# Low halves of one more activation block stored instead of recomputed, with a reordered queue around the down projection

## What was changed

- One more block of each chunk's activations (the fourth, a22) is stored split, in `a_pair`, instead of raw in `a_keep`; the split is one copy and one subtraction of 1024 columns instead of 512. In each late step the split load becomes four blocks in one piece (1024 KB instead of 512 KB), the raw load one block instead of two, and the splitting on the chip 512 columns instead of 1024. P2 now takes its activations from the split load, so this load waits until P2 of step s - 2 is done, no longer P7.
- P5 and P6 swap PSUM banks in the down projection, and the waits of their first entries with them.
- `turn_a(NCH, 1)`, the transposition of the last chunk, stands after entry 1 instead of entry 2.
- In the loop of chunks, VectorE's `middle_y` and `middle_zw` stand one entry later, ScalarE's `split_sums` and `keep_sums` one entry earlier.
- VectorE makes the low part of the last entry's weights before the first four takes instead of behind them, `block_lo` stands behind the weight sums, and the scaling of one row block comes ahead of the last takes.
- The last step's loads are no longer split around the pair load, and each row block of the output is stored by one DMA of 1 MB instead of two of 512 KB.

```diff
--- before.py
+++ after.py
@@ -227,7 +227,7 @@
 
         sA = at("sA", [P, 2, S], F32, 17024)
         vg_hi = at("vg_hi", [P, 2, S], F32R, 21120)
-        a1_lo = at("a1_lo", [P, S], F32R, mix + 12 * S * 4)
+        a1_lo = at("a1_lo", [P, 2, S], F32R, mix + 12 * S * 4)
         s1_lo = at("s1_lo", [P, S], F32R, mix + 14 * S * 4)
         s3_lo = at("s3_lo", [P, S], F32R, 17024 + S * 4)
         sB = at("sB", [P, S], F32, mix + 28 * S * 4)
@@ -360,12 +360,12 @@
         DOWN = [x for s in range(STEPS) for x in down_order(s)]
...
-        PAIR_E = [max(e for e, x in enumerate(DOWN) if x[0] == s and x[1] in ("P1", "P5", "P7")) + 1
+        PAIR_E = [max(e for e, x in enumerate(DOWN) if x[0] == s and x[1] in ("P1", "P5", "P7", "P2")) + 1
                   for s in range(STEPS)]
-        DBANK = [{"P1": 0, "P5": 2, "P6": 4, "P4": 6, "P7": 0, "P2": 4, "P3": 2},
-                 {"P1": 6, "P5": 0, "P6": 4, "P4": 2, "P7": 6, "P2": 4, "P3": 0}]
+        DBANK = [{"P1": 0, "P5": 4, "P6": 2, "P4": 6, "P7": 0, "P2": 2, "P3": 4},
+                 {"P1": 6, "P5": 0, "P6": 2, "P4": 4, "P7": 6, "P2": 2, "P3": 0}]
         D_RAW = {"P1": 0, "P5": 1, "P6": 2, "P4": 3, "P7": 0, "P3": 1, "P2": 2}
-        D_BLK = {"P1": 0, "P5": 1, "P6": 2, "P4": 3, "P7": 0, "P2": 2, "P3": 3}
+        D_BLK = {"P1": 0, "P5": 1, "P6": 2, "P4": 3, "P7": 0, "P2": 1, "P3": 2}
...
-                part = slice(5, 7) if late else slice(2, 4)
-                sp.dma_start(d_raw[s % 2][:], a_keep[j * P:(j + 1) * P, part, :])\
+                part = slice(6, 7) if late else slice(2, 4)
+                sp.dma_start(d_raw[s % 2][:, 0:part.stop - part.start, :], a_keep[j * P:(j + 1) * P, part, :])\
                     .then_inc(da_ld[s % 2], 16)
 
             def down_pairs(s):
 
                 n, late, j = down_step(s)
                 sp.wait_ge(u_used, 28 * NU - 9 + 6 * s if s < 2 else E0 + PAIR_E[s - 2])
-                blocks = slice(4, 8, 2) if late else slice(0, 4)
-                sp.dma_start(d_hl[s % 2][:, 0:4:late + 1, :].bitcast(F32), a_pair[j * P:(j + 1) * P, blocks, :])\
+                sp.dma_start(d_hl[s % 2][:, 0:4, :].bitcast(F32), a_pair[j * P:(j + 1) * P, 4 * late:4 * late + 4, :])\
                     .then_inc(dp_ld[s % 2], 16)
...
-                if s < STEPS - 1:
-                    down_loads(s)
-                    down_pairs(s)
-                else:
-                    down_loads(s, (0, 1))
-                    down_pairs(s)
-                    down_loads(s, (2,))
+                down_loads(s)
+                down_pairs(s)
...
-                    part = slice(half * 2 * S, (half + 1) * 2 * S)
                     sp.wait_ge(y_ok[half], n + 1)
-                    sp.dma_start(out[0, tb * P:(tb + 1) * P, part], x2[:, tb, part]).then_inc(y_out, 16)
-            sp.wait_ge(y_out, 32 * TB)
+                sp.dma_start(out[0, tb * P:(tb + 1) * P, :], x2[:, tb, :]).then_inc(y_out, 16)
+            sp.wait_ge(y_out, 16 * TB)
...
-                    A(vg_hi[:, 0, :], pairs[:, 0, :], ACT.Copy).then_inc(sh_ok, 1)
-                    act.dma_start(a_keep[rows, 5, :], pairs[:, 1, :]).then_inc(at_st[0], 16)
+                    A(vg_hi[:].rearrange("p b t -> p (b t)"), stT[0][:].rearrange("p q t -> p (q t)"), ACT.Copy).then_inc(sh_ok, 1)
                     act.wait_ge(sh_ok, 3 * u - 1)
-                    act.dma_start(a_pair[rows, 0, :], vg_hi[:, 0, :].bitcast(F32)).then_inc(ah_st, 16)
+                    act.dma_start(a_pair[rows, 0:6:5, :], vg_hi[:].bitcast(F32)).then_inc(ah_st, 16)
...
-                act.dma_start(a_pair[rows, 2, :], a1_lo[:].bitcast(F32)).then_inc(at_st[0], 16)
+                act.dma_start(a_pair[rows, 2:8:5, :], a1_lo[:].bitcast(F32)).then_inc(at_st[0], 16)
...
+                            split_sums(u, rows)
                         if e == 14:
                             keep_low_a1(u, rows)
-                            split_sums(u, rows)
+                            keep_sums(u, rows)
                         if e == 15:
-                            keep_sums(u, rows)
                             keep_lows(u, rows)
...
-                A(d_hl[s % 2][:, 4:6, :], d_raw[s % 2][:], ACT.Copy).then_inc(dah_ok, 1)
+                count = 1 if late else 2
+                A(d_hl[s % 2][:, 4:4 + count, :], d_raw[s % 2][:, 0:count, :], ACT.Copy).then_inc(dah_ok, 1)
...
             scaled_out(0, 2)
+            square(0, 2, 9, 12)
             scaled_out(1, 3)
-            square(0, 2, 9, 12)
...
-                V_.tensor_tensor(a1_lo[:], stT[0][:, 0:2, :].rearrange("p k t -> p (k t)"), vg_hi[:, 0, :].bitcast(F32),
-                                 ALU.subtract).then_inc(sl_ok, 1)
+                V_.tensor_tensor(a1_lo[:].rearrange("p b t -> p (b t)"), stT[0][:].rearrange("p q t -> p (q t)"),
+                                 vg_hi[:].bitcast(F32).rearrange("p b t -> p (b t)"), ALU.subtract).then_inc(sl_ok, 1)
...
-                        if e == 17:
-                            middle_y(u)
...
                         if e == 17:
+                            middle_y(u)
+                        if e == 18:
                             middle_zw(u)
...
+                count = 1 if down_step(s)[1] else 2
                 dve.wait_ge(dah_ok, s + 1)
-                V_.tensor_tensor(d_hl[s % 2][:, 6:8, :], d_raw[s % 2][:], d_hl[s % 2][:, 4:6, :].bitcast(F32),
-                                 ALU.subtract).then_inc(dal_ok, 1)
+                V_.tensor_tensor(d_hl[s % 2][:, 6:6 + count, :], d_raw[s % 2][:, 0:count, :],
+                                 d_hl[s % 2][:, 4:4 + count, :].bitcast(F32), ALU.subtract).then_inc(dal_ok, 1)
...
-                if e == len(DOWN) - 1:
-                    dve.wait_ge(pre_ok, 14)
-                    take(0, 0, 1)
-                    take(1, 0, 2)
-                    take(0, 1, 3)
-                    final_mean(2, 2)
-                    take(1, 1, 4)
                 down_lo(e)
                 if e == 2:
                     sum_up(NCH)
@@ -2122,9 +2108,6 @@
                     join_high(NCH)
                 if e == 4:
                     join_low(NCH)
-                for s in range(2, STEPS):
-                    if e == END_E[s - 2] + 4:
-                        block_lo(s)
...
+                for s in range(2, STEPS):
+                    if e == END_E[s - 2] + 4:
+                        block_lo(s)
                 for i in range(4):
                     if e == FIRST_E[2 * NCH + 2 + 2 * i]:
                         join_late(i)
                     if e == FIRST_E[2 * NCH + 10 + i]:
                         gain(i)
-            final_mean(3, 4)
+            dve.wait_ge(pre_ok, 14)
+            take(0, 0, 1)
+            take(1, 0, 2)
+            take(0, 1, 3)
+            final_mean(2, 2)
+            take(1, 1, 4)
             dve.wait_ge(x_ld[0], 16 + 64)
             scaled_out(0, 2)
             take(2, 0, 5)
+            final_mean(3, 4)
             take(2, 1, 6)
+            scaled_out(1, 3)
             take(3, 0, 7)
             take(3, 1, 8)
-            scaled_out(1, 3)
             final_mean(0, 7)
...
-                    pe.wait_ge(*{(0, "P1"): (end_ok, 6 * NCH - 10), (0, "P5"): (end_ok, 6 * NCH - 8),
-                                 (0, "P6"): (end_ok, 6 * NCH - 6), (0, "P4"): (tr_sb, 4 * NCH),
+                    pe.wait_ge(*{(0, "P1"): (end_ok, 6 * NCH - 10), (0, "P5"): (end_ok, 6 * NCH - 6),
+                                 (0, "P6"): (end_ok, 6 * NCH - 8), (0, "P4"): (tr_sb, 4 * NCH),
...
-                if e == 2:
+                if e == 1:
                     turn_a(NCH, 1)
                 if e == 3:
                     turn_a(NCH, 0)
```

More of the change, by code:

```diff
@@ L557, in chunk_kept @@
             def chunk_kept(c):
-                sp.wait_ge(at_st[0], 32 * (c + 1))
+                sp.wait_ge(at_st[0], 16 * (c + 1))
                 sp.wait_ge(at_st[1], 32 * (c + 1))
@@ L562, in chunk_kept, with down_loads @@
                 sp.wait_ge(ah_st, H0 + 32 * (c + 1))
-            def down_loads(s, which=range(4)):
+            def down_loads(s):
                 n, late, j = down_step(s)
@@ L574, in down_loads @@
                                                 ((lower, near), (lower, far), (upper, far), (upper, near))):
-                    if i not in which:
-                        continue
                     sp.dma_start(DRAW[s % 2][i].rearrange("p (k c) -> p k c", k=2),
@@ L1162, in block_hi @@
             def block_hi(s):
+                late = down_step(s)[1]
                 act.wait_ge(da_ld[s % 2], 16 * (s // 2 + 1))
@@ L1239, in _ @@
                 if e == 9:
-                    keep_low_a1(NCH, slice(NU * P, NCH * P))
                     split_sums(NCH, slice(NU * P, NCH * P))
                 if e == 10:
+                    keep_low_a1(NCH, slice(NU * P, NCH * P))
                     keep_sums(NCH, slice(NU * P, NCH * P))
@@ L1927, in middle_y @@
                 dve.wait_ge(u_used, 28 * u - 28 + 15)
```

(4 more changed lines are left out.)

## The computation

```python
def swiglu(h, w_gate, w_up, w_down):
    return (jax.nn.silu(h @ w_gate) * (h @ w_up)) @ w_down

h = rmsnorm(x, g_norm2[l]) * (1.0 + sc2) + sh2
x = x + gt2 * swiglu(h, w_gate[l], w_up[l], w_down[l])
return rmsnorm(x, g_final)
```

## The kernel as it stood

| | before |
|---|---|
| time, median of 3 runs | 2273.19 us (2272.28 to 2274.43) |
| the profiled execution, its own time | 2273.19 us |
| span of its profile | 2271.2 us |
| TensorE matmul (PE) busy | 2196.9 us, 97% |
| TensorE weight load (PEld) busy | 1816.6 us, 80% |
| VectorE (DVE) busy | 1739.1 us, 77% |
| ScalarE (ACT) busy | 955.4 us, 42% |
| device memory read / written | 430.45 MB / 37.23 MB |

### Profiler output for the unedited kernel

How to read it: one execution, slowest core, us unless ns; L and a number is a source line. 1 busy time by engine, 2 the same in 40 slices (tenths; PEclk the granted TensorE clock), 3 DMA queues, 4 the chain that set the end, 5 groups by cost and what they waited for, 6 DMA issues and landing times. The chain is left out here.

```text
span 2271.2 us, 27713 instructions
## 1 busy us (share of the span) xinstructions
PE 2196.9 (97%) x10118; PEld 1816.6 (80%) x10118; DVE 1739.1 (77%) x2024; ACT 955.4 (42%) x1230; POOL 208.7 (9%) x74
## 2 busy tenths in 40 slices
PE   5999999999999999998999999999999999999996
PEld 5878878888887788787888888888888878888875
DVE  5968667475667657667888888988888889789987
ACT  4333232323246312544444444444444544565544
POOL 0001424343320011100000000000000000000000
PEclk7999999999999999999999999999999999999998
DMA  9943444444442568225444454454454689989885
GB/s 361 380 141 128 160 156 149 148 148 159 175 148 93 213 252 309 97 60 191 166 159 166 167 177 170 154 178 171 167 175 169 227 321 395 330 310 373 319 279 220
DMA packets 225866, 468.95 MB, mean 206 GB/s; under 512 B 17504, under 2 KB 62832, under 8 KB 213744
## 3 DMA queue, kind: packets, MB, share of 16 engines
q1 hardware_dynamic: 206640, 434.29, 53.6%
q10 hardware_dynamic: 19136, 33.44, 4.2%
HBM read 430.45 MB, written 37.23 MB: 206 GB/s over the span
## 5 line engine op out<-in xcount | busy, mean ns | idle before, releaser
L1062 ACT ACTIVATE whi<-wraw 128x1024 fp32r<-128x1024 f32 x200 | 209.4, 1058 | 251.7 <-DVE wraw L1857 149.5
L1838 DVE TENSOR_TENSOR wlo<-wraw,whi 128x1024 fp32r<-128x1024 f32 x200 | 239.9, 1220 | 66.4 <-ACT whi L1062 66.4
L2175 PE MATMUL ps<-h_hi,whi 128*128 128x512 f32 x680 | 271.7, 399 | 0.0
L2177 PE MATMUL ps<-h_hi,wlo 128*128 128x512 f32 x680 | 267.0, 393 | 0.0
L2176 PE MATMUL ps<-h_lo,whi 128*128 128x512 f32 x680 | 266.6, 392 | 0.0
L2175 PE MATMUL ps<-whi,d_hl 128*128 128x512 f32 x616 | 242.7, 394 | 8.8 <-DVE wlo L1987 3.2
L2175 PE MATMUL ps<-whi,sk_hi 128*128 128x512 f32 x640 | 250.9, 392 | 0.0
L2177 PE MATMUL ps<-whi,sk_lo 128*128 128x512 f32 x640 | 249.4, 390 | 0.0
L2176 PE MATMUL ps<-wlo,sk_hi 128*128 128x512 f32 x640 | 249.4, 390 | 0.0
L2176 PE MATMUL ps<-wlo,d_hl 128*128 128x512 f32 x616 | 241.1, 391 | 0.0
L2177 PE MATMUL ps<-whi,d_hl 128*128 128x512 f32 x616 | 241.0, 391 | 0.0
(11 more groups left out here) (360 smaller groups left out, 4123.0 us busy)
## 6 DMA issues: line engine op xcount, KB each, us to landing
araw<-in_w_ada SPq DMA_DIRECT2D x64, 1024.0 KB, 6.3
wraw<-in_w_gate SPq DMA_DIRECT2D x88, 512.0 KB, 3.7
wraw<-in_w_up SPq DMA_DIRECT2D x88, 512.0 KB, 4.6
wraw<-in_w_down SPq DMA_DIRECT2D x88, 512.0 KB, 6.6
wraw<-in_w_in SPq DMA_DIRECT2D x38, 1024.0 KB, 5.1
d_raw<-a_keep SPq DMA_DIRECT2D x44, 512.0 KB, 7.7
acc<-in_w_down SPq DMA_DIRECT2D x44, 512.0 KB, 7.8
d_hl<-a_pair SPq DMA_DIRECT2D x22, 1024.0 KB, 10.8
```

The source lines that it names most:

```text
L1062: A(EHI[e % 4], src, ACT.Copy).then_inc(uhi_ok, 1)
L1838: V_.tensor_tensor(ELO[e % 4], src, EHI[e % 4].bitcast(F32), ALU.subtract).then_inc(ulo_ok, 1)
L2175: pe.matmul(o, w_hi, m_hi, start=first, stop=False)
L2177: return pe.matmul(o, w_lo, m_hi, start=False, stop=last)
```

## Timing with the edit

Change in run time: +1.7%.

The changed kernel takes 2311.8 us (median of 4 runs, 2308.22 to 2318.21) against 2273.09 us before: a ratio of 1.0173, with a 95% interval of 1.0149 to 1.0197. It is slower by 38.7 us. The span of its profile is 2311.5 us; TensorE is busy for 2211.5 us (96%), VectorE for 1734.9 us (75%), ScalarE for 953.0 us (41%).

The account below looks back on a forecast made before the run. TensorE was taken to bound the kernel wherever the change acts, up to the last 15 us. The terms -2 + 1 + 0.5 + 0.8, near +0.3 us, gave 2273.6 us, range 2269.5 to 2280.

Parts of the forecast that it names:

- A slower kernel: Whole kernel: slower by over 0.2%, chance 0.23; within 0.2% had 0.62 and faster by over 0.2% had 0.15.
- The step that failed: Loop of chunks: TensorE waits for nothing, so the wider splits and moved middle sums stay hidden; no time was added.
- The waits of the late steps for `block_lo`: Down projection, second half: three waits of P2 for a split block, 2.4 us, go; about 2 us taken off.
- The start of the down projection: First entries: a 0.8 us wait becomes 3.8, mostly replacing a later 2.6; +0.5 us, perhaps +1 more, summed as +1.
- The late loads of 1 MB: Late steps: 256 KB more per 8.2 us, load issued 2.7 us later, still about 11 us ahead; 0 to +1 us.
- the way to 2283 us: Late steps: the 1 MB split load lands after its use, 20 steps lose 0.5 us each; no chance of its own.
- The wait of 3.2 us: Tail: taken as TensorE's wait for the last low part, off the path of VectorE, which works without gap from 2247.
- The tail: End of the kernel: last squares no longer hidden, +0.3 us; last loads and coarser stores, about 0.5; together +0.8 us.

## Review

### Why the prediction was wrong

The prediction of 2273.6 us, with a range up to 2280, missed by 38 us. A slower kernel had been given a chance of 0.23, but for another reason than the one that came.

**The step that failed.** The prediction said that in the loop of chunks TensorE waits for nothing, so the wider splits there and the moved middle sums stay hidden. From the absence of waits it took that there was room for any move, and did not read how much room. The sum that entry 17 of a pass needs (`middle_zw`) ended at 1159.07 us and the matmul started at 1160.12: 1.05 us to spare. The change delays the sum by 3.7 us in a pass, so TensorE waits ten times, 1.3 us in the first pass and 2.6 us in the nine others.

**The main cause.** Two moves in the loop, made worse by the wider split. `split_sums`, one entry earlier, makes ScalarE stand idle (3.46 us in the pass shown) for VectorE's low part of a1 ahead of the copy of entry 14, so all copies behind it come late, by 2.5 us at entries 16 and 17: 1.4 us of this goes when ScalarE's order is put back, and 1.1 us stays, because the wider low part takes longer. `middle_y` and `middle_zw`, one entry later, put `middle_zw` another 1.3 us back. With both moves taken back and everything else of the change left in, the kernel took 2272.3 us, against 2273.4 us before (ratio 0.9995, 0.9986 to 1.0005). With the two moves alone in the kernel before it took 2294.7 us. Each engine's order put back alone gave 2286.8 us (ScalarE's) and 2284.7 us (VectorE's): 25 and 27 us come back from one, and the other then gives back the rest, 12 to 15 us.

The order of instructions counts here because ScalarE and VectorE take them strictly one after another: ScalarE's copy for entry 14 needs nothing of `split_sums` and still waited for it. The Trainium skill states the rule, in "PSUM — Partial Sum Buffer", section "Engine vs sequencer instructions": the queues of these engines are first in, first out. The trace agrees: the copy starts at 1230.93, behind the two copies of `split_sums` at 1229.06 and 1229.60.

**Why 38.7 us and not 25.** The ten waits sum to 25.0 us, while nine passes alone grow by 40.9 us. Part of the rest is how waits are counted: idle time starts at the modelled end of the last matmul, 0.39 us after its start, while the next one would have started after 0.23 us. So with the two moves alone and the clock at 1.00, a pass is 1.7 us longer for a wait of 1.6 us (79.8 us, from the end of one wait at 1165.49 to the next at 1245.31, instead of a ninth of 702.8, 78.1). By that measure nine waits of 2.6 us come to some 25 us. The remaining 15 us or so, an estimate from these rows, is the clock: behind each wait of 2.6 us the granted clock is 0.50 for 3 us or more, matmuls start 0.43 us apart instead of 0.23, and TensorE is busy for 719.9 us in the nine passes instead of 703.0. Waits of 1.6 us (the two moves alone) and 1.2 us (ScalarE's order put back) leave the clock of this loop at 1.00. So the last microsecond of delay per pass cost more than the first. That is also what the wider split does: with the old order it costs nothing, with the new order it takes the kernel from 2294.7 to 2311.8 us, by lengthening the wait from 1.5 to 2.5 us on average and bringing the clock down. The Trainium skill, in "TensorE: Matmul & The Clock Gate", section "What's actually happening", describes a gate that passes fewer pulses to an engine that has been idle, down to 1.2 GHz; the rows agree with that.

**The points outside the loop.** These were small, and some of them were read wrongly.
- The waits of the late steps for `block_lo`, 2.4 us, are gone, as forecast (about 2 us).
- The start of the down projection was said to swap a wait of 0.8 us for one of 3.8 and give a later one of 2.6 back, +0.5 us and perhaps +1 more; the sum took +1. The waits there are 7.5 us after (1.8, 1.5 and 4.2 us), against 4.0 before (0.8 and 3.2). TensorE now stops 1.8 us ahead of entry 1 for its PSUM bank, which the prediction had left out, and then 1.5 us for the transposition, together near the 3.8. But nothing is given back: TensorE waits 4.2 us for a block that VectorE splits on the chip. ScalarE comes to it late, after 5.5 us of waiting for the larger store, and `block_lo` itself now stands behind the weight sums. The start was undersized by about 2.5 us.
- The late loads of 1 MB were put at 0 to +1 us, with a load still about 11 us ahead of its use, and the way to 2283 us was that 20 of them come late. In the late steps TensorE waits for one of them only, the last. The products of the last two steps are interleaved, so this load was issued at 2275.88, only 5.2 us before P7 of the last step was due; it landed at 2283.14, and the matmul started at 2283.27 after 2.0 us of idleness. VectorE's low part for the same product ended at 2283.13, so the load alone is not shown to cost anything.
- The wait of 3.2 us that the prediction took for that of the last low part is the one at this same place, P7 of the last step, five products before the end. Moving the low part of the last product is not what shortened it to 2.0 us; what did stays open.
- All waits of the down projection sum to 9.5 us, against 9.6 before, and yet it takes 439.8 us from the first to the last matmul instead of 442.1. They are four instead of seven, and the 3.2 us near the end were followed by a lower clock (0.83 from 2238 to 2248 us), the 2.0 us were not (1.00 from 2280 to 2290 us). The forecast had neither gain, so it is luck that they made up for the undersized start.
- The tail, from the last matmul to the end, is 15.2 us against 15.0; +0.8 us had been forecast.

### What to carry to other kernels

An engine that waits for nothing is not an engine with unlimited room around it. Before calling a moved instruction hidden, take one pass of the loop and read when its result is ready and when the consumer starts; the difference (here 1.05 us) is the budget, together with what the engine itself idles just ahead of it (here 0.47 us), and every in-order neighbour that is moved ahead of it draws on the same budget, once per pass. Two moves that cost 11 to 13 us each when the other is absent cost 38.7 us together (all with the wider split), because a longer idle gap of TensorE was also followed by a lower clock.

### What the runs showed of the hardware that was not expected

- In this loop each of nine gaps of 2.6 us in TensorE's matmuls was followed by a granted clock of 0.50 for 3 us or more, and gaps of 1.2 and 1.6 us by none. The length of one gap does not settle it: in the kernel before with both orders changed, a gap of 2.91 us at the start of the down projection was followed by the full clock.

```profile
1862.15 0.50 PE L2175 MATMUL ps<-whi,d_hl 128*128 128x512 f32 x1 [2.91 <-DMA d_hl<-a_pair]
```

```profile
1862.00:1865.00 3.00, 2.85 (x12) 1.00 1.04 402
```

- A wait costs more than the profile lists, even at a clock of 1.00. With VectorE's order put back the waits of a pass are 0.7 us, and the nine passes are 11.3 us longer (714.1 against 702.8), 1.3 us each. Around one of them:

```profile
1158.32 0.39 PE L2169 MATMUL ps<-whi,q_lo 128*128 128x512 f32 x1
1159.01 0.49 PE L2167 MATMUL ps<-whi,q_hi 128*128 128x512 f32 x1 [0.30 <-DVE vg L1933]
1159.34 0.40 PE L2168 MATMUL ps<-wlo,q_hi 128*128 128x512 f32 x1
```

  The start at 1159.01 is 0.69 us behind the last one instead of 0.23, so the delay is 0.46 us where 0.30 is listed, and the next start comes 0.33 us later instead of 0.23. With 0.26 us of this kind for each of the two waits, 0.7 us listed becomes 1.2 to 1.3 us.
